# First block of a two-block model: order of the value transposes and of the first attention head

**Trace summary.** How to read it: one execution, slowest core, us unless ns; L and a number is a source line. 1 busy time by engine, 2 the same in 40 slices (tenths; PEclk the granted TensorE clock), 3 DMA queues, 4 the chain that set the end, 5 groups by cost and what they waited for, 6 DMA issues and landing times.

```text
span 940.0 us, 16844 instructions
## 1 busy us (share of the span) xinstructions
PE 880.9 (94%) x6755; PEld 842.9 (90%) x6755; DVE 520.5 (55%) x1090; ACT 465.8 (50%) x899; POOL 618.3 (66%) x360
## 2 busy tenths in 40 slices
PE   5999999999999998999999979999899899998996
PEld 4994999899989898999999979999788799997896
DVE  3304111489928537654331125879974659799655
ACT  5435656633356436544444444444557554545672
POOL 4712655545557997999999887776843877665142
PEclk9999999999999999999999998999999989998988
DMA  8523643333433455456546671744220527455001
GB/s 264 171 78 104 209 134 108 119 128 97 135 111 101 149 182 177 136 185 204 193 139 172 193 220 57 223 137 138 87 90 2 180 60 226 141 157 197 1 1 45
DMA packets 134477, 128.07 MB, mean 136 GB/s; under 512 B 6496, under 2 KB 132064, under 8 KB 134400
## 3 DMA queue, kind: packets, MB, share of 16 engines
q1 hardware_dynamic: 133920, 126.20, 43.0%
q10 hardware_dynamic: 480, 0.79, 0.3%
HBM read 125.80 MB, written 1.05 MB: 135 GB/s over the span
## 4 chain that ended last, share of the span: by engine, by line
PE 80%; DVE 8%; POOL 4%; ACT 4%; DMA 2%; issue 2%; DVEq 0%; ACTq 0%
PE PS L596 21%; PE PS L598 21%; PE PS L597 21%; PE PS L814 3%; POOL w_lo L1115 3%; PE PS L587 2%; DMA ring<-in_w_in 1%; PE PS L1004 1%; PE PS L975 1%; PE PS L947 1%; ACT w_hi L1238 1%; DVE zoneB L1968 1%; PE PS L780 1%; DVE zoneB L1682 1%; DVE PS L1913 1%
## 5 line engine op out<-in xcount | busy, mean ns | idle before, releaser
L1115 POOL TENSOR_TENSOR w_lo<-ring,w_hi 128x1024 fp32r<-128x1024 f32 (+1 forms) x235 | 539.7, 2310 | 248.8 <-ACT w_hi L1238 238.0
L596 PE MATMUL PS<-x_hi,w_hi 128*128 128x256 f32 (+2 forms) x1560 | 461.9, 296 | 20.1 <-POOL x_lo L1125 8.4
L598 PE MATMUL PS<-x_hi,w_lo 128*128 128x256 f32 (+2 forms) x1560 | 448.5, 288 | 0.0
L597 PE MATMUL PS<-x_lo,w_hi 128*128 128x256 f32 (+2 forms) x1560 | 447.6, 287 | 0.0
L596 PEld LDWEIGHTS PS<-x_hi,w_hi 128*128 128x128 f32 (+1 forms) x1560 | 298.7, 192 | 24.9 <-issue 21.2
L597 PEld LDWEIGHTS PS<-x_lo,w_hi 128*128 128x128 f32 (+1 forms) x1560 | 298.1, 191 | 1.5 <-issue 0.2
L598 PEld LDWEIGHTS PS<-x_hi,w_lo 128*128 128x128 f32 (+1 forms) x1560 | 298.2, 191 | 0.0
L1238 ACT ACTIVATE w_hi<-ring 128x1024 fp32r<-128x1024 f32 (+2 forms) x233 | 235.5, 1014 | 84.1 <-PE PS L598 79.2
L1913 DVE SCALAR_TENSOR_TENSOR PS<-zoneA,cols,PS 128x256 f32<-128x256 f32 x240 | 98.6, 483 | 0.2
L1221 ACT ACTIVATE zoneA<-PS 128x272 f32<-128x272 f32 (+3 forms) x76 | 29.4, 387 | 134.4 <-PE PS L598 134.4
L1221 ACT ACTIVATE zoneB<-PS 128x256 f32<-128x256 f32 (+4 forms) x115 | 40.9, 379 | 89.2 <-DVE PS L1880 39.1
(11 more groups left out here) (283 smaller groups left out, 1194.3 us busy)
## 6 DMA issues: line engine op xcount, KB each, us to landing
ring<-in_w_in SPq DMA_DIRECT2D x58, 1024.0 KB, 5.4
ring<-in_w_ffn_in SPq DMA_DIRECT2D x22, 1024.0 KB, 5.1
ring<-in_w_out SPq DMA_DIRECT2D x12, 1024.0 KB, 5.1
ring<-in_w_ffn_out SPq DMA_DIRECT2D x16, 704.0 KB, 4.6
ring<-in_w_mla_o SPq DMA_DIRECT2D x4, 1024.0 KB, 5.3
ring<-in_w_hg_o SPq DMA_DIRECT2D x4, 1024.0 KB, 5.1
ring<-in_w_kv_b SPq DMA_DIRECT2D x2, 1024.0 KB, 5.2
ring<-in_w_q_b SPq DMA_DIRECT2D x2, 768.0 KB, 4.5
```

The costliest lines, as they stand in the source:

```text
L596: mm(out_, hi_w, hi_x, start=start, stop=False)
L597: mm(out_, hi_w, lo_x, start=False, stop=False)
L598: return mm(out_, lo_w, hi_x, start=False, stop=stop)
L1115: sub(lo_w, src, hi_w, ALU.subtract).then_inc(sem("w_lo"), 1)
```

**Timings so far.**

| | before |
|---|---|
| median of 3 runs | 940.99 us (939.26 to 941.46) |
| profiled execution | 941.85 us, its span 940.0 us |
| PE busy | 880.9 us, 94% of the span |
| POOL busy | 618.3 us, 66% |
| DVE busy | 520.5 us, 55% |
| ACT busy | 465.8 us, 50% |
| mean granted TensorE clock | 0.974 of full speed |
| chain that ended last | PE 80%, DVE 8%, POOL 4%, ACT 4%, DMA 2%, issue 2% |

**Computes.**

```python
u = rms_norm(h, mix_pre_g[l])                      # 272 tokens: 16 meta + 256
proj = u @ w_in[l]
hq, hf, hi, hg, cq, ckv, kpe, gates = jnp.split(proj, splits, axis=-1)
lower_bounds = jnp.cumsum(jax.nn.softmax(lb_logits, axis=0), axis=0)
fgate = lbh + (1.0 - lbh) * jax.nn.sigmoid(split(f_pre))        # f_pre is hf
o = hgrn2_chunk_scan(qh, 1.0 - fgate, split(i), jnp.log(fgate)) # i is hi, the values
...
s = jnp.where(kpos <= qpos, (q_nope @ k_nope + q_pe @ k_pe) * scale, -jnp.inf)
p = jax.nn.softmax(s, axis=-1)                     # 8 heads, two tiles of 128 queries
...
gate_a, gate_b = jnp.split(jax.nn.sigmoid(gates + b_gate[l]), 2, axis=-1)
```

**Modification.** The two gate chunks move: gate2 from behind the second value head to behind the fourth, gate3 from behind the fifth to behind the eighth. In the attention's beginning, ACT runs a small Exp first (which loads the function's table), then the first step's exponential and scaling, and only then the exponentials of the lower bounds and the rounding of the weight pieces hg10 and hg11; DVE masks the first step's scores before it works out the lower bounds.

```diff
-TURN_FILL = {2: (2,), 5: (3,)}
+TURN_FILL = {4: (2,), HEADS: (3,)}
 ORDER += [part("gate", 0), part("gate", 1)]
 for _h in range(HEADS):
     ORDER += [part("gate", _c) for _c in TURN_FILL.get(_h, ())] + [("vT", _h)]
+ORDER += [part("gate", _c) for _c in TURN_FILL[HEADS]]
 ORDER += LEVEL_FILL
...
                 done(nc.tensor.transpose(b[0:META, 2 * P:3 * P], hi[:, h, 0:META], ident))
+            for c in TURN_FILL[HEADS]:
+                chunk(*part("gate", c), X, META)
             out_of_psum(pe, "vT", HEADS - 1)
...
-            act.wait_ge(sem("lb_shift"), 2)
-            af(lb_e0, lb_e0, ACT.Exp).then_inc(sem("lb_exp"), 1)
-            af(lb_e1, lb_e1, ACT.Exp).then_inc(sem("lb_exp"), 1)
-            for c in range(HEADS + 2, HEADS + 4):
-                round_piece(SPLIT[part("hg", c)])
+            warm(ACT.Exp)
...
             for s in range(MLA_N + 2):
                 attention_step(s, "mla", ...)
+                if s == 0:
+                    act.wait_ge(sem("lb_shift"), 2)
+                    af(lb_e0, lb_e0, ACT.Exp).then_inc(sem("lb_exp"), 1)
+                    af(lb_e1, lb_e1, ACT.Exp).then_inc(sem("lb_exp"), 1)
+                    for c in range(HEADS + 2, HEADS + 4):
+                        round_piece(SPLIT[part("hg", c)])
...
                 take("vT", h, v_meta[0:META, h * P:(h + 1) * P], rows=META, c0=2 * P, n=P)
+            for c in TURN_FILL[HEADS]:
+                take_gate(c)
...
-            dve.wait_ge(sem("lb_exp"), 2)
-            link(v.tensor_tensor(lb_m, lb_e0, lb_e1, ALU.add))
-            link(v.reciprocal(lb_m, lb_m))
-            link(v.tensor_tensor(lb, lb_e0, lb_m, ALU.mult))
-            link(v.tensor_scalar(oml, lb, -1.0, 1.0, ALU.mult, ALU.add))
...
             for s in range(MLA_N):
                 attention_step(s, "mla", ...)
+                if s == 0:
+                    dve.wait_ge(sem("lb_exp"), 2)
+                    link(v.tensor_tensor(lb_m, lb_e0, lb_e1, ALU.add))
+                    link(v.reciprocal(lb_m, lb_m))
+                    link(v.tensor_tensor(lb, lb_e0, lb_m, ALU.mult))
+                    link(v.tensor_scalar(oml, lb, -1.0, 1.0, ALU.mult, ALU.add))
```

**Predicted.** The prediction took PE to bound the kernel in both stretches, so only its idle gaps could be won: 940.99 - 2.1 (value heads) - 0.1 (attention) = 938.8 us, with 936.8 to 940.7 us in eight cases of ten.

**After the run.** New time over old: 0.9971, so close to no change.

| | before | after |
|---|---|---|
| median | 939.92 us (938.04 to 942.01, 16 runs) | 937.27 us (935.14 to 940.06, 16 runs) |
| ratio to before | | 0.9971, 95% interval 0.9961 to 0.9981 |
| profiled execution, its span | 941.85 us, 940.0 us | 935.78 us, 933.9 us |
| mean granted clock in it | 0.974 | 0.980 |

The kernel became 2.7 us faster (939.92 x 0.0029; by the interval 1.8 to 3.7 us). The two profiled executions are 6.1 us apart, more than twice that, so the traces have to be read for where the time went. In the kernel after, the same instructions stand at other lines: of PE L596 is L597, L759 is L760, L776 is L777, L801 is L802, L814 is L817, L823 is L826 and L993 is L996; of ACT L1221 is L1224, L1238 is L1241 and L1368 is L1367 (L1371 with the values' part alone).

What follows compares the result with a forecast made beforehand.

Steps and rivals of the forecast that it cites:

- both waits among the value heads, 2.1 us: Value heads: PE's waits before gate3 (0.32 us) and the first level (1.78 us) go; most of 2.1 us won.
- gate2 and gate3 fall into different banks: Value heads: the new order puts both gate chunks in different banks, so the 0.32 us before gate3 goes.
- an earlier first head of the attention: First attention head: PE gains 1.11 us, then waits one step later behind ACT's rounding; about 0.1 us remains.
- a condition that the prediction named itself: Attention's second step: if the weights behind the second rounding land earlier, the whole 1.1 us more would come, 937.8 us.
- the way to a slower kernel: Value heads: copies hold banks of heads five to eight, last copies end about a microsecond late; 942.0 us, slower 0.06.
- The sum, 938.8 us: Whole kernel: 940.99 us less 2.1 us from the value heads and 0.1 us from the attention.

Runs made afterwards that it cites:

- the values' part alone: Kernel before with only gate2 behind the fourth and gate3 behind the eighth value head: 939.5 us, ratio 0.9991; second time 938.24 us, ratio 0.9977.
- the attention's part alone: Kernel before with only the attention's first mask and exponential put ahead of bounds and roundings, gate chunks as before: 939.48 us, ratio 0.9997.

**Why the prediction was right, and where a step was off.**

The main cause of the outcome: PE no longer stands still among the value heads. Before, it waited 0.32 us ahead of one gate chunk, and 1.78 us ahead of the recurrence's first level for ACT's copies of the last heads; with a gate chunk behind the eighth head those copies end (181.91) before PE does with the chunk (182.18). The values' part alone shortens the stretch from the attention's first scores to the end of the levels from 165.54 us to 163.29 and, in a second execution, 163.07 us; its whole time was 0.9977 of before (0.9965 to 0.9990) beside the whole change at 0.9975 (0.9962 to 0.9987), after a first measurement of 0.9991 (0.9978 to 1.0004). Compared at the same mean granted clock, 0.978, the kernel before took 938.3 us (mean of 20 executions), the values' part alone 936.4 (4), the whole change 935.6 (4) and the attention's part alone 938.3 (3).

**That both waits among the value heads, 2.1 us, are won.** Right. PE and ACT were forecast to meet within 0.4 us, PE last; they did, 0.27 us apart, PE last. The trace gives 2.2 to 2.3 us (from the first head's transposes to the first level 10.80 us before and 8.57 after), a little over the 2.1 us of the two waits. A printed wait counts only from the modelled end of the last matmul: from the last head's transposes to the first level PE needed 2.27 us before (182.58 to 184.85), where a head in a row takes 0.33 us (182.25 to 182.58), so that stall cost 1.94 us, not 1.78. Some went the other way: heads five to eight now follow each other at up to 0.42 us, held by ACT's copies.

**That gate2 and gate3 fall into different banks, which ends the 0.32 us.** The wait is gone, but the bank is at most a part of the reason. With the change, gate2's copy out of its bank ends at 179.27, just when gate3 starts right behind the last head. Before, gate3 started 0.14 us after that copy. So gate3 in gate2's bank would have started at about 179.41, an estimate from these rows: the other bank is worth some 0.14 us, and the rest of the 0.32 us goes because gate3 comes later, behind one head more. The banks were not tried by themselves.

**That an earlier first head of the attention leaves about 0.1 us of its 1.11 us.** Right in the mechanism, and near enough in size. ACT came to the rounding earlier and waited longer for the same weights, 2.05 us instead of 1.21, and PE's wait came up again one step later with 1.25 us. With the attention's part alone the kernel stayed at 0.9997 of before (0.9984 to 1.0009). With the whole change and that one rounding moved behind the second step's exponential, the wait did not come at all, and the levels ended 1.46 us sooner than in the first trace of the whole change and 0.74 us sooner than in the second. The size of what remains depends on when the weights land, a condition that the prediction named itself. In three traces with the earlier first head ACT began to round them 7.29 to 7.40 us behind the first scores, and the third step's transposes came after 9.65 to 9.77 us, where the three traces without it have 9.52 to 9.74: nothing remained. In a fourth, with the rounding begun after 6.56 us, they came after 8.93: 0.6 to 0.8 us remained. The Trainium skill, page "Perfetto Trace Analysis", section "Tensor Engine Instruction (MATMUL, LD_WEIGHTS)", calls ACT a strict first-in, first-out engine. The trace agrees: ACT stood at the rounding until 100.72 and reached the second step's exponential only at 101.68.

**That copies of four heads hold the banks of the next four and push the first level past its old place (the way to a slower kernel).** It did not come: the copies held PE by about 0.1 us a head for three heads. The held bank is real when six heads follow each other: with gate2 put back behind the second head PE waited 1.18 us for a bank, and the first level started 1.28 us later than with the whole change. Even then it came 9.85 us behind the first head, ahead of the 10.80 us of before.

**The sum, 938.8 us.** It was counted from a median of 940.99 us of three runs; the larger set has 939.92 us. The forecast gain of 2.2 us stands against 2.7 us (1.8 to 3.7) measured. Up to the end of the levels, two traces of the whole change are 2.29 and 3.01 us shorter than the one trace of before; the 0.72 us between them is there in full at the attention's third step (9.65 against 8.93 us behind the first scores), where the weights landed sooner. That the sum's start lay 1.07 us above the larger set's median is the luck of three runs.

What would have misled is the pair of profiles: 940.0 and 933.9 us, 6.1 us apart. Of these 0.51 us were there ahead of the change, 2.29 us are the change, and 3.1 us came at two places where TensorE ran for some us at the lower clock before and not after, behind equal waits. The same program profiled twice with the whole change has it both ways: from 895 to 900 us the granted clock was 1.00 in one execution and 0.50 in the other, with spans of 933.9 and 938.8 us. That place makes 1.95 of the 4.9 us (7.58 and 9.53 us between the same two waits); others lie at places such as 710 to 715 us (clock 1.00 and 0.69) and 865 to 870 us (0.91 and 0.50). The Trainium skill, page "TensorE: Matmul & The Clock Gate", section "Part 1: The HAM clock gate (the "warmup" mystery)", says that the gate's watch runs on its own and does not start with the kernel, so that the same kernel may differ from run to run. That the same program differs is what these two executions show; what set it off was not tested.

It stays open whether a change of some us tips such places more often one way. The kernel with the late rounding is 0.74 to 1.46 us shorter in its trace up to the levels' end, and its whole time, 0.9975 (0.9964 to 0.9985), does not show that against the whole change. Its twelve executions had a mean clock of 0.973, against 0.974 and 0.975 in the two sets of the whole change; at the same clock it was faster by 0.5 to 0.6 us.

**What to carry to other kernels.**

When a stage begins with a hand-over (transpose, copy out, use), put a piece of independent work of the waiting engine behind the last transpose, and spread the others so that no more transposes follow each other than there are buffers: here the first was worth 0.95 us and the second 1.28 us. Taking a wait off an engine that executes in order helps only up to the next thing it waits for; look one step further in the trace, and if a load lands there whose work can be put later, move that work behind the urgent one. For a change of a quarter of a per cent, compare the same waits in two traces and subtract their starts: the spans of two executions can differ by more than the change. Compare whole times at the same granted clock as well, where the record has it.

**What the runs showed of the hardware.**

In or just behind waits of 1 to 2 us TensorE sometimes fell to 1.2 GHz for some us and sometimes did not. Behind the wait of about 2 us on POOL (337.82 before, 334.92 after) the clock over the next 5 us was 0.66 before and 1.00 after, and the drop cost 1.57 us. Near 895 us, at a wait of 1.05 us that follows one of 0.84 us, the clock over 5 us was 0.50 before and 1.00 after, and the drop cost 1.56 us. There are several such places in a run. The 28 executions of the whole change spread over 935.14 to 940.63 us, the fastest at a mean clock of 0.980 and the slowest at 0.969.

The weights that ACT waited for in the attention's first steps did not land at a fixed time: in seven traces their rounding began 6.34 to 7.40 us behind the first scores.
